# A decoder block with two linear-attention mixers: order of the first rows, of one chunk's sums and of the last two chunks, and another form of the closing norm

**Profile.** The page is one execution under the profiler, slowest core; times in us unless marked ns, Lnnn a source line. Parts: engine busy times, 40 slices in busy tenths (PEclk is TensorE's granted clock), DMA queues, the critical chain, the costliest instruction groups (busy, mean ns, idle before and its releaser), DMA issues. The chain is left out here.

```text
span 692.8 us, 14614 instructions; the slowest of 8 cores (688.7 to 692.8 us)
## 1 busy us (share of the span) xinstructions
PE 639.0 (92%) x6262; PEld 532.6 (77%) x6262; DVE 429.6 (62%) x553; ACT 359.4 (52%) x514; POOL 188.5 (27%) x326
## 2 busy tenths in 40 slices
PE   4999999999999886999999999999988899999994
PEld 4676899878787775798887978888856576888883
DVE  3533554152564867787778788644567456877774
ACT  3816544242553558657567664333455456766662
POOL 2541207512141835272535717060000000000000
PEclk9899999999999999899999999999799898888898
DMA  8533102401012026200041023013179926899920
GB/s 254 179 93 64 42 31 100 144 32 61 31 61 70 1 70 198 70 11 10 11 131 14 10 49 96 10 30 104 61 214 327 345 88 228 291 340 345 330 101 31
DMA packets 32466, 81.03 MB, mean 117 GB/s; under 512 B 18673, under 2 KB 19858, under 8 KB 25618
## 3 DMA queue, kind: packets, MB, share of 16 engines
q1 hardware_dynamic: 32402, 80.10, 36.5%
HBM read 78.52 MB, written 1.57 MB: 116 GB/s over the span
## 5 line engine op out<-in xcount | busy, mean ns | idle before, releaser
L2607 DVE TENSOR_TENSOR tail_w_lo<-ring,tail_w_hi 128x2048 fp32r<-128x2048 f32 x43 | 98.2, 2292 | 29.6 <-ACT tail_w_hi L2525 29.6
L676 POOL TENSOR_TENSOR proj_w_lo<-proj_w,proj_w_hi 128x512 fp32r<-128x512 f32 x52 | 68.4, 1340 | 137.4 <-ACT proj_w_hi L507 137.2
L455 PE MATMUL banks<-proj_h_hi,proj_w_hi 128*128 128x512 f32 (+3 forms) x296 | 105.4, 356 | 0.1
L455 PE MATMUL banks<-proj_h_hi,proj_w_lo 128*128 128x512 f32 (+3 forms) x296 | 102.2, 345 | 0.0
L455 PE MATMUL banks<-proj_h_lo,proj_w_hi 128*128 128x512 f32 (+3 forms) x296 | 102.1, 345 | 0.0
L2525 ACT CAST tail_w_hi<-ring 128x2048 fp32r<-128x2048 f32 x43 | 81.8, 1909 | 32.3 <-PE banks L2405 22.9
L1916 POOL TENSOR_TENSOR shared<-shared 64x14 f32<-64x14 f32 (+6 forms) x112 | 39.2, 350 | 110.0 <-DMA shared<-raw_blocks 101.9
L507 ACT CAST proj_w_hi<-proj_w 128x512 fp32r<-128x512 f32 (+1 forms) x54 | 30.1, 605 | 70.5 <-PE banks L455 68.2
L455 PEld LDWEIGHTS banks<-proj_h_hi,proj_w_hi 128*128 128x128 f32 x296 | 56.5, 191 | 10.4 <-issue 3.4
L455 PEld LDWEIGHTS banks<-proj_h_hi,proj_w_lo 128*128 128x128 f32 x296 | 56.4, 190 | 7.4
L455 PEld LDWEIGHTS banks<-proj_h_lo,proj_w_hi 128*128 128x128 f32 x296 | 56.6, 191 | 6.4 <-issue 0.2
(11 more groups left out here) (418 smaller groups left out, 1494.1 us busy)
## 6 DMA issues: line engine op xcount, KB each, us to landing
ring<-in_units SPq DMA_DIRECT2D x53, 1024.0 KB, 8.7
proj_w<-in_w_in SPq DMA_DIRECT2D x27, 512.0 KB, 3.3
z_rwkv<-in_x SPq DMA_DIRECT2D x8, 512.0 KB, 11.1
mem_early_tok<-in_mem SPq DMA_DIRECT2D x2, 512.0 KB, 5.8
consts<-in_consts SPq DMA_DIRECT2D x1, 514.0 KB, 14.0
raw_blocks<-consts SPq DMA_DIRECT2D x8, 64.0 KB, 2.4
shared<-raw_blocks SPq DMA_DIRECT2D x8, 64.0 KB, 2.2
solved_blocks<-shared SPq DMA_DIRECT2D x8, 64.0 KB, 1.9
```

What stands on the lines that cost most here:

```text
L455: mm = nc.tensor.matmul(bank[:, u, h, 0:width], a[:, u, kt, :], b[:, kt, cols], start=(kt == 0 and m == 0), stop=(kt == KD - 1 and m == 2))
L676: nc.gpsimd.tensor_tensor(rest, w[:, n % RAW, ks, some], w_hi[:, n % 2, ks, some].bitcast(F32), ALU.subtract).then_inc(w_split, 1)
L2607: tt(w_lo[:, u, :], ring.unit(dve, n, UNIT)[:, 0, :], w_hi[:, u, :].bitcast(F32), ALU.subtract).then_inc(w_split, 1)
```

**Old kernel.**

| what | value |
|---|---|
| time, median of 3 runs | 698.87 us (698.36 to 699.52) |
| profiled execution, its own time | 694.7 us |
| its span, slowest core (core 4) | 692.8 us (all cores 688.7 to 692.8) |
| TensorE busy | 639.0 us (92%) |
| VectorE, ScalarE, GpSimd busy | 62%, 52%, 27% |
| TensorE busy 40 to 60 us | 20.00 of 20.00 us |
| TensorE busy 100 to 180 us | 79.86 of 80.00 us |
| TensorE busy 180 to 300 us | 107.83 of 120.00 us |
| granted clock 236.40 to 240.00 us | 0.61 |
| granted clock 516 to 521 us | 0.66 |
| first half of the first weight tile | 20.98 us to 25.0 us |
| its second half begins | 32.45 us |
| first turn of chunk 1's keys begins | 249.77 us |

**Computes.**

```python
def rwkv7_mixer(z, ...):            # the close
    y = rwkv7_scan(r_h, w_h, k_h, v_h, -kk, kk * a_h)
    mean = jnp.mean(y, axis=-1, keepdims=True)              # over the 64 values of a head
    var = jnp.mean(jnp.square(y - mean), axis=-1, keepdims=True)
    y = (y - mean) * lax.rsqrt(var + RWKV_LN_EPS) * ln_g.reshape(H, N) + ln_b.reshape(H, N)
    bonus = jnp.sum(r_h * k_h * r_k, axis=-1, keepdims=True) * v_h
    y = (y + bonus).reshape(B, T, RWKV_WIDTH) * g.astype(f32)

def hybrid_layer(x, mem, ...):
    h = rms_norm(x, norm_mix_g)
    z = h @ w_in
    x = x + jnp.concatenate([gla_mixer(z[..., :N_GLA_COLS], ...),
                             rwkv7_mixer(z[..., N_GLA_COLS:], ...)], axis=-1) @ w_out
    x = x + memory_cross_attention(rms_norm(x, ...), rms_norm(mem, ...), wq_mem, wkv_mem, wo_mem)
    x = x + swiglu_ffn(rms_norm(x, norm_ffn_g), w_gate_up, w_down)
```

**Modification.** The order of loads, turns, gains and rests of the first rows changes; the sums of chunk 1's keys move behind the tile that they split; in chunk 7 one product of the memory moves behind the chunk's own; at the close the root and the reciprocal are taken of one value for each token and head, which is then repeated over the head's 64 values and turned by TensorE; four products of constants leave the close, and four small ones that turn the inverse come in.

```diff
--- before.py
+++ after.py
@@ -265,12 +265,11 @@
                 sp.dma_start(k.parameters, k.sources[1]).then_inc(k.loaded, 16)
                 for c in range(1, NC):
                     sp.dma_start(tok[:, c, :], rows[c]).then_inc(x_landed[c], 16)
-                    if c == 5:
-                        sp.dma_start(k.con[:, P:], k.sources[0][:, P:]).then_inc(k.others_loaded, 16)
-                    if c == 2:
+                    if c == 3:
                         load_w(0)
                     if c == 4:
                         load_w(1)
+                sp.dma_start(k.con[:, P:], k.sources[0][:, P:]).then_inc(k.others_loaded, 16)
                 load_w(2)
                 sp.dma_start(wa2_sb[BA_ROW:BA_ROW + 1, :], k.row["gla_ba"]).then_inc(loaded, 16)
                 for n in range(2):
@@ -418,7 +417,7 @@
                     elif at == end_of("v2"):
                         keys.key_norms(1)
                         keys.logits(1)
-                    elif at == amid("v3"):
+                    elif at == end_of("v3"):
                         keys.cumsum(1)
                     elif at == end_of("g_lo0"):
                         keys.turn_keys(1)
@@ -469,11 +468,11 @@
                     pe.wait_ge(odd_split, NC // 4 * (h + 1))
 
                 pe.wait_ge(k.loaded, 32)
-                for c in range(6):
+                for c in range(5):
                     turn_rows(c)
                 both_split(0)
                 products(0, 0)
-                for c in range(6, NC):
+                for c in range(5, NC):
                     turn_rows(c)
                 products(1, 0)
                 both_split(1)
@@ -677,11 +676,11 @@
                                                 ALU.subtract).then_inc(w_split, 1)
 
                 for c in range(0, NC, 2):
+                    if c == 2:
+                        rest_w(0)
                     pool.wait_ge(rounded, c + 1)
                     nc.gpsimd.tensor_tensor(chunk(h_lo, c), full[:, 0], chunk(h_hi, c).bitcast(F32),
                                             ALU.subtract).then_inc(even_split, 1)
-                    if c == 2:
-                        rest_w(0)
                     if c == 4:
                         rest_w(1)
                 for n in range(2, n_w - 2):
@@ -856,9 +855,12 @@
                 dve.wait_ge(k.loaded, 32)
                 gain(0)
                 gain(1)
-                for c in range(1, NC - 1, 2):
+                gain(2)
+                rest_h(1)
+                gain(3)
+                for c in range(3, NC - 1, 2):
+                    rest_h(c)
                     gain(c + 1)
-                    rest_h(c)
                     gain(c + 2)
                 rest_h(NC - 1)
                 dve.wait_ge(rooted, 1)
@@ -935,9 +937,9 @@
 FIN_PE = ("chunk_h", "removal", "removed", "state", "outputs")
 FIN_ACT = ("keep_w", "keep_u", "keep_y")
 FIN_DVE = ("keep_h", "entered", "state_sum", "state")
-CLOSE_PE = ("means", "variances")
+CLOSE_PE = ("means", "variances", "inv_stds")
 CLOSE_ACT = ("centred_sq", "roots")
-CLOSE_DVE = ("bonus_v", "with_bias", "bonus_gated", "gates_gained", "centred", "gained", "inv_std", "normed", "written")
+CLOSE_DVE = ("bonus_v", "with_bias", "bonus_gated", "gates_gained", "centred", "gained", "inv_std", "inv_wide", "normed", "written")
 
 OWN_STEPS = {PREP_PE: ("gates", "bonus"), PREP_ACT: ("gates", "bonus"), PREP_DVE: ("key_r", "bonus_rk"),
              FIN_PE: ("outputs",), FIN_ACT: ("keep_y",),
@@ -1366,6 +1368,10 @@
     if len(x.shape) == 2:
         return x.rearrange("p (n b) -> p n b", b=width)
     return x.rearrange("p h (n b) -> p h n b", b=width)
+
+
+def inv_std(t):
+    return t.yroot[:, 0, 0:RH]
 
 
 def over_chunks(core):
@@ -1521,8 +1527,6 @@
         pe.wait_ge(t.core_dve, at(CORE_DVE, f"left{LEVELS[-1]}_b", c))
         pe.wait_ge(t.core_act, at(CORE_ACT, "last", c))
         keys.act_prep(c, "keep_k")
-        if c:
-            pe.wait_ge(memory.by_dve, done_by(MEM_DVE, f"added{c - 1}_1"))
         p, px = t.p[c % HELD], t.px[c % 2]
         for h in range(RH):
             s = slice(h * RN, (h + 1) * RN)
@@ -1546,6 +1550,8 @@
 
     def removed(c):
         p, px = t.p[c % HELD], t.px[c % 2]
+        if c:
+            pe.wait_ge(memory.by_dve, done_by(MEM_DVE, f"added{c - 1}_1"))
         pe.wait_ge(t.fin_act, at(FIN_ACT, "keep_w", c))
         pe.wait_ge(t.fin_dve, at(FIN_DVE, "entered", c))
         outs = [bank[:, 4 + h % 2, (h // 2) * RN:(h // 2 + 1) * RN] for h in range(RH)]
@@ -1594,14 +1600,18 @@
         memory.product(pe, LAST, 0, 1)
         gla_rows.product(pe, bank[:, 4, :], 0, (2,))
         pe.wait_ge(t.close_act, at(CLOSE_ACT, "centred_sq", c))
-        mm(bank[:, 7, :], const["pair_ones"], flat2(t.ysq[:, :, :]), start=True, stop=True).then_inc(t.close_pe, 1)
+        for f in range(RT):
+            ins = mm(bank[:, 7, 2 * f:2 * f + 2], t.ysq[:, f, :], const["pair_ones"][:, 0:P:RN], start=True, stop=True)
+        ins.then_inc(t.close_pe, 1)
         gla_rows.product(pe, bank[:, 4, :], 0, (3,))
-        gla_rows.product(pe, bank[:, 5, :], 1, range(4))
+        gla_rows.product(pe, bank[:, 5, :], 1, (0,))
+        pe.wait_ge(t.close_dve, at(CLOSE_DVE, "inv_wide", c))
+        for f in range(RT):
+            ins = mm(bank[:, 6, f * P:(f + 1) * P], t.ysq[:, f, :], const["ident"], start=True, stop=True)
+        ins.then_inc(t.close_pe, 1)
+        gla_rows.product(pe, bank[:, 5, :], 1, (1, 2, 3))
         for e in range(2):
             memory.product(pe, LAST, 1, e)
-        for _ in range(4):
-            mm(bank[:, 0, :], const["ident"], k.idle, start=True, stop=True)
-
 
     def core(c, prev, after, nxt):
         p = t.p[c % HELD]
@@ -1692,11 +1702,13 @@
                     keys.cumsum(nxt)
         if prev is not None:
             pe.wait_ge(t.fin_dve, at(FIN_DVE, "state_sum", prev))
-        if c:
+        if c and nxt is not None:
             memory.product(pe, c - 1, 1, 1)
         if nxt is not None:
             keys.bonus(nxt)
         chunk_h(c)
+        if nxt is None:
+            memory.product(pe, c - 1, 1, 1)
         if c == 0:
             dve(f"left{last}_b")
             memory.norm_tensor(pe, 0)
@@ -1833,7 +1845,7 @@
         memory.keep(act, LAST, 1)
         memory.round_w(act, LAST, 1)
         act.wait_ge(t.close_pe, at(CLOSE_PE, "variances", c))
-        fn(t.yroot[:, :, :], t.flat(7), ACT.Sqrt, scale=1.0 / RN, bias=k.eps[:, 2:3]).then_inc(t.close_act, 1)
+        fn(inv_std(t), bank[:, 7, 0:RH], ACT.Sqrt, scale=1.0 / RN, bias=k.eps[:, 2:3]).then_inc(t.close_act, 1)
 
     def core(c, prev, after, nxt):
         def pe(name):
@@ -2081,9 +2093,11 @@
         tt(y, y, t.gates[:, :, :], ALU.mult).then_inc(t.close_dve, 1)
         memory.rest_w(dve, LAST, 1)
         dve.wait_ge(t.close_act, at(CLOSE_ACT, "roots", c))
-        recip(t.yroot[:, :, :], t.yroot[:, :, :]).then_inc(t.close_dve, 1)
+        recip(inv_std(t), inv_std(t)).then_inc(t.close_dve, 1)
         own_close("inv_std")
-        tt(y, y, t.yroot[:, :, :], ALU.mult).then_inc(t.close_dve, 1)
+        nc.vector.tensor_copy(t.ysq[:, :, :].rearrange("p f (e n) -> p (f e) n", n=RN), wide(inv_std(t), RN)).then_inc(t.close_dve, 1)
+        dve.wait_ge(t.close_pe, at(CLOSE_PE, "inv_stds", c))
+        tt(y, y, t.flat(6), ALU.mult).then_inc(t.close_dve, 1)
         own_close("normed")
         tt(t.r, y, t.bonus[:, :, :], ALU.add).then_inc(t.close_dve, 1)
         for e in range(2):
@@ -2163,9 +2177,11 @@
                     memory.norm_rstd(dve)
                 if nxt is not None:
                     keys.decays(nxt)
-        if c:
+        if c and nxt is not None:
             memory.add(dve, c - 1, 1)
         keep_h(c)
+        if nxt is None:
+            memory.add(dve, c - 1, 1)
         if c == 0:
             for m in range(MC):
                 memory.norm_gain(dve, m)
```

**Forecast.** TensorE, busy 92% of the span, was taken to set the time, so its waits count. First rows +1.8, chunk 1's sums -2.1, chunk 7 -0.2, close -1.1 sum to -1.6 us: 697.3 us, range 694.8 to 700.0.

**After the run.** The edit hardly moved the run time (+0.37%).

| what | before | changed |
|---|---|---|
| time, median of 17 executions each | 698.36 us | 700.55 us |
| ratio of times | | 1.0037, interval 1.0021 to 1.0053 |
| profiled execution, its own time and its span | 694.7 and 692.8 us | 701.33 and 699.6 us |
| spans of the eight cores | 688.7 to 692.8 us | 689.5 to 699.6 us |
| TensorE busy | 639.0 us (92%) | 635.8 us (91%) |

The change costs 2.6 us by the ratio (0.37% of 698.4). Executions in which a die was held at a lower clock are left out of all ratios; where a kernel had hardly any others it has no ratio and is read by its trace.

What follows compares the result with a forecast made beforehand.

Steps and rivals of the forecast that it cites:

- the first rows: Start of the kernel: chunk 5's turn behind TensorE's first product delays the second half of the first weight tile; 1.8 us lost.
- the move of chunk 1's sums: Chunk 1's keys: ScalarE wait of 2.18 us and 1.4 us of low clock go, 1.6 us wait comes; 2.1 us gained.
- a series of eight passes: First rows: gains, roundings, rests and a square of chunks 5 to 7 behind chunk 5's turn, 1.05 to 1.25 us each.
- the begin of the series: First rows: chunk 5's turn follows the first product of 4.0 us and ends near 24.7 us.
- The earlier first product: First rows: rest of chunk 3 goes ahead of a 1.23 us gain, so TensorE's product begins near 19.75, not 20.98 us.
- Chunks 6 and 7: Forecast for chunk 7 only: held-back product hides a 0.8 us wait, but rounding and entry state come later; 0.2 us gained.
- The close: Close: 3.35 us reciprocal and 3.6 us idle products go, about 1.4 us wait comes; tail starts 1.1 us earlier.
- a way to the other side: Slower case: the new 1.8 us first-rows wait lowers the clock (1.4 us more) and keys come later than counted; 700.3 us.

**Why the prediction was wrong.**

The forecast was 1.6 us less; measured were 2.6 us more (ratio 1.0037, interval 1.0021 to 1.0053). The cause of the loss against the kernel before is one line: chunk 5's rows are turned behind TensorE's first product instead of ahead of it. With that line alone changed, the kernel before became slower by a ratio of 1.0043 (1.0022 to 1.0064), and the second half of the first weight tile began at 36.7 us instead of 32.4. With everything else of the first rows changed and that line left alone, the ratio was 1.0006 (0.9979 to 1.0033). With all of the first rows' change taken back and the rest kept, it was 0.9985 (0.9961 to 1.0009).

The forecast missed by more than this line's loss, which it had in part: two of its terms failed. It put the first rows at 1.8 us lost, and 3.8 came. It put the move of chunk 1's sums at 2.1 us gained, and 0.4 was lost on the median core. That is 2.0 and 2.5 us of a miss of 4.2.

- **First rows: the path was right, the size was not.** The prediction said that the turn behind the product would start a series of eight passes late and lose 1.8 us. The series was counted well: 9.5 us predicted, 9.35 to 9.37 us measured on every core. The loss was 3.8 us on the median core. The term that was mis-sized is the begin of the series: 24.7 us predicted, 26.7 us measured on the median core. Of these 2.0 us, 0.2 are a later first product, 1.6 its length and 0.2 the turn. The prediction took 4.0 us for it, from one core of the kernel before. That counts to the begin of the last of its 16 products; to the next instruction it was 4.2 us there, 4.5 us in the median of the eight cores, and 5.6 us in the changed kernel. The length goes with the clock: on the slowest core TensorE stood idle for 4.16 us, the granted clock in the 3 us behind was 0.50 (1.2 GHz), and products of 512 columns followed each other at 0.43 us instead of 0.23. The Trainium skill, in "TensorE: Matmul & The Clock Gate", section "What's actually happening", says that the clock is throttled by default and that activity releases it; the trace agrees (0.50 behind the idle time, 1.00 from 23 us on). That the empty place made the product slow is shown only in part. Over all traces the product took 5.0 to 6.4 us with the turn behind it (16 cores, median 5.5) and 3.7 to 6.3 us with the turn ahead (48 cores, median 4.7): the spreads overlap. The medians differ by 0.8 us, an estimate of what the turn's place does to the product. With the rest of the first rows changed and the turn left ahead the product was slow too, 5.1 us in the median, and the second half began at 33.0 us, 0.6 us late: a slow product costs its full length only where the series hangs behind it.
- **The earlier first product: 1.2 us predicted, 0.7 measured,** and worth nothing by itself. With the turn ahead and VectorE's order changed, the median core began it at 20.5 to 20.6 us (20.7 before): the turn itself waits for rows that land at 18.6 us. Where the turn had gone, VectorE's rest of chunk 3 met a GpSimd pass and took 1.75 us in place of 1.22 on the slowest core.
- **Chunk 1's sums: this step failed.** 2.1 us of gain were predicted, on the ground that a wait of 2.18 us and 1.4 us of lower clock would both go and a wait of 1.6 us come. The stretch that holds them took 33.9 to 35.0 us with the sums moved (four kernels, eight cores each) and 32.4 or 34.0 without. The old wait did go. In its place came a wait for VectorE of 1.27 to 2.40 us by core, another of 0.59 us for GpSimd's rest, and the lower clock again: 0.57 to 0.79 between 250 and 258 us, where it stood at 1.00 on all cores before. The prediction put VectorE's four passes at 0.7 us each; they took 1.75, 1.03, 1.21 and 1.21 us beside GpSimd. With GpSimd's mask products moved out of their way, the last three took 0.69 us each, and the turn of these keys began 1.5 us earlier. The Trainium skill, in "SBUF — State Buffer", section "Who interferes with whom", says that a VectorE instruction with two inputs from SBUF contends with a GpSimd instruction that reads SBUF; the traces agree, and here both sides lengthened (GpSimd's two rests from 2.52 to 3.48 us). And the 1.4 us that the prediction booked for the clock behind the old wait were not lost on every core: two of eight in the kernel before, and 12 of 16 in two kernels on another chip, had kept it and the stretch of 32.4 us. On such cores the move costs 1.5 us or more, not 0.4.
- **Chunks 6 and 7: 0.2 us predicted, 0.8 measured, and not where the prediction looked.** It spoke of chunk 7 alone. There nothing came (6.66 us against 6.63), for the reason that it gave: the entry state comes later by as much. But the order changes in chunk 6 too, as the changed branch is taken for both; there the rounding lies behind the entry state and not ahead of it, and 0.8 us came (5.80 us against 6.63).
- **The close: the size was right.** 1.1 us predicted, 1.06 measured on every core (16.63 to 15.57). TensorE's wait for the wide inverse was 0.71 us, not 1.4.

The prediction had named a way to the other side, 700.3 us, and 700.55 were measured. The number came near by luck. Its first half was that the new wait ahead of the second half of the tile would lower the clock. That wait came, 1.57 to 1.62 us on every core, but the clock behind it, from 36 to 44 us, was 1.00 on all of them; the clock was low in the first product, before 26 us. Its second half, keys later than counted, did come true.

The parts now sum to +3.8 + 0.4 (chunk 1's sums, median) - 0.8 - 1.1 = +2.3 us, against +2.2 us between the medians and +2.6 by the ratio. The trace doesn't bear this sum out in every stretch. From chunk 7's norms to the tail the median core won back 3.4 us, of which chunk 6 and the close account for 1.9; the tail then lost 2.8 us. For the other 1.5 us there is a likely place: between 460 and 510 us the mean granted clock of the eight cores was 0.90 before and 0.94 after, and it varied by core in kernels with and without the change, so the change need not have made it.

What stays open is the tail. Its instructions are the same in both kernels; it took 163.5 to 168.1 us by core before and 167.1 to 169.2 after, at a clock of 0.81 to 0.89 and 0.81 to 0.83 between 600 and 660 us. On another chip it took 157.2 to 160.2 us with the turn alone moved and 157.3 to 158.8 us with the first rows as before and the rest changed, at a clock of 0.98 to 1.00. Whether the change had a hand in the first chip's clock wasn't tried.

**What to carry to other kernels.**

Before work that fills the time ahead of a wait is moved behind a product, follow what hangs on its result: here that was a series of 9.4 us. Price the product at the length that it has on all cores and at the clock that it may run at behind idle time, not at that of one core. When steps of VectorE move, look at what GpSimd does at their new place: their length is not theirs alone. A wait that is removed may come back at the next meeting point, and the lower clock with it. Read the condition of a changed branch for each value of its index, not for the last one only.

**What the runs showed of the hardware.**

- VectorE passes of 128x512 with both inputs in SBUF took 0.69 us with no GpSimd pass beside them, and 1.03 to 1.76 us beside GpSimd passes over 128 partitions (rests of 128x512, mask products of 128x256); GpSimd's four mask products took 3.85 us in the kernel before and 4.57 to 4.58 beside VectorE's. Beside GpSimd's small passes over 64 partitions the loss fell on the other side: in the kernel before VectorE's took 0.69 to 0.77 us, and GpSimd's 64x50 pass took 0.67 us, where it took 0.29 us with VectorE idle in the changed kernel.
- A wait of 2.18 us was followed by a lower clock on six cores of eight in the kernel before (0.72 against 1.00 between 236 and 242 us) and on 4 of 16 in two kernels on another chip. The wait and the instructions were the same.
- The same tail took 163.5 to 169.2 us at a granted clock of 0.81 to 0.89 (600 to 660 us) on one chip. On two others it took 155.9 to 160.2 us at 0.98 to 1.00, and 174 to 176 us on two cores, 2 and 3, that stood at 0.81 in three traces while the other six were at 1.00. So absolute times of two chips say nothing of a kernel; ratios on one chip do.
- In the kernel before, seven of eight cores had a stretch between 464 and 500 us at 0.50, of some 10 us on six of them and 17 us on one, although TensorE's longest wait there was 0.8 us. Its place differed by core, and stretches of this kind came in kernels with and without the change.
